# A hybrid layer with 32 experts: one TensorE loop for experts 3 to 29, the crowded-expert branch moved to the end, the biases of expert 12 in a row

## What was changed

- `LAST` becomes 30, so that TensorE's loop covers experts 3 to 29 in nine passes, and so does SyncE's. The straight period and the second loop are gone. `together` now holds for 3 to 29.
- `embeddings` stands in a branch at the head of the loop, taken in pass 3, ahead of `up` of expert 12. It now waits for VectorE's additions of expert 11, and it includes the four bias matmuls, in a row, into banks of their own. VectorE adds those four to `X2` ahead of its part of expert 12.
- The gates and what follows them on each engine now stand ahead of the crowded-expert branch; the branch ends with a second run of them. The gate products and results lie in the place of the ring that held expert 31's first piece, and the store reads them there.

```diff
-        LAST = FIRST + 8 * PERIOD
+        LAST = FIRST + 9 * PERIOD
 
         def together(n, c):
 
-            return FIRST <= n <= LAST and spot(n, c) < PLACES - 1
+            return FIRST <= n < LAST and spot(n, c) < PLACES - 1
...
+        GSIG = place(OVER[0])[:, 0:TB * D].rearrange("p (t d) -> p t d", t=TB)
+        X3_SQ = place(OVER[0])[:, TB * D:2 * TB * D].rearrange("p (t d) -> p t d", t=TB)
...
+        BIAS = (GX, ATB, 6, 7)
...
@@ sync @@
+            def store(run):
+
+                for i, (t, cols, _) in enumerate(PARTS):
+                    sp.wait_ge(S["fin_set"], len(PARTS) * run + i + 1)
+                    sp.dma_start(out[0, t * P:(t + 1) * P, cols], GSIG[:, t, cols]).then_inc(S["stored"], 16)
+
+            store(0)
             with sp.If(crowd > CAP):
...
+                store(1)
+                sp.wait_ge(S["stored"], 16 * 2 * len(PARTS))
             sp.wait_ge(S["stored"], 16 * len(PARTS))
...
@@ vector @@
-            with dve.Fori(1, ASIDE + 1) as e:
+            with dve.Fori(1, ASIDE) as e:
                 expert(M, e)
+            for q in range(4):
+                t, c = divmod(q, 2)
+                dve.wait_ge(S["bias_full"], q + 1)
+                part = X2[:, t, 512 * c:512 * (c + 1)]
+                dve.tensor_tensor(part, part, bank[BIAS[q]][:, :], ALU.add).then_inc(S["bias_add"], 1)
+            expert(M, ASIDE)
...
+            finish(0)
             with dve.If(crowd > CAP):
...
@@ tensor @@
-                    if bias_too:
-                        own = slice(E * q, E * (q + 1))
-                        pe.matmul(bank[SCATTER[q]][:, :], GT[own, t, :], BDOWN[own, :], start=True, stop=False)
...
+            def embeddings():
+
+                pe.wait_ge(M["sc_add"], 4 * ASIDE)
+                pe.wait_ge(M["xs_set"], ASIDE + 1)
+                pe.wait_ge(S["ple_in"], 32)
...
+                pe.wait_ge(S["pt_set"], 1)
...
+                pe.wait_ge(S["down_bias_in"], 16 * 4)
+                pe.wait_ge(S["gt_set"], 1)
+                pe.wait_ge(S["pp_set"], 2)
+                for q in range(4):
+                    own = slice(E * q, E * (q + 1))
+                    pe.matmul(bank[BIAS[q]][:, :], GT[own, q // 2, :], BDOWN[own, :], start=True,
+                              stop=True).then_inc(S["bias_full"], 1)
...
-            with pe.Fori(0, (ASIDE - FIRST) // PERIOD) as g:
-                period(g)
-            period((ASIDE - FIRST) // PERIOD, True)
-            with pe.Fori((ASIDE - FIRST) // PERIOD + 1, (LAST - FIRST) // PERIOD) as g:
-                period(g)
+            with pe.Fori(0, (LAST - FIRST) // PERIOD) as g:
+                with pe.If(g == (ASIDE - FIRST) // PERIOD):
+                    embeddings()
+                for j in range(FIRST, FIRST + PERIOD):
+                    n = g * PERIOD + j
+                    here = ring_piece(j, g)
+                    up(M, n, here)
+                    gather(M, n + 1)
+                    down(M, n, here)
...
+            gates()
+            with pe.If(crowd > CAP):
+                pe.wait_ge(S["pg_sig"], len(PARTS))
...
+                gates()
```

More of the change, by code:

```diff
@@ L797, in _, with gated @@
                 last.then_inc(S["xt3_late"], 1)
+            def gated(run):
+                for t in range(TB):
+                    act.wait_ge(S["x3_set"], TB * run + t + 1)
+                    act.activation(X3_SQ[:, t, :], X2[:, t, :], ACT.Square, accum_out=SSQ[:, 4 + t:5 + t]).then_inc(S["x3_sq"], 1)
+                act.wait_ge(S["x3_ms"], 2 * run + 1)
+                act.activation(RSTD[:, 4:6], SSQ[:, 4:6], ACT.Sqrt).then_inc(S["x3_root"], 1)
+                act.wait_ge(S["x3_ms"], 2 * run + 2)
+                for i, (t, cols, at) in enumerate(PARTS):
+                    act.wait_ge(S["pg_full"], len(PARTS) * run + i + 1)
+                    act.activation(GSIG[:, t, cols], bank[at][:, 0:cols.stop - cols.start], ACT.Sigmoid,
+                                   scale=RSTD[:, 4 + t:5 + t]).then_inc(S["pg_sig"], 1)
+            gated(0)
             with act.If(crowd > CAP):
@@ L801, in _ @@
                         expert(M, E + e * PASSES + j)
[L802 to L814, removed]
+                gated(1)
         @block.vector
@@ L1263, in _ @@
                         add_up(M, n)
-                dve.memset(MARK, 0.0).then_inc(S["over_done"], 1)
+                dve.wait_ge(M["sc_add"], 4 * E * (PASSES + 1))
+                for t in range(TB):
+                    dve.memset(MARK, 0.0).then_inc(S["x3_set"], 1)
+                    dve.wait_ge(S["x3_set"], TB + t + 1)
                 dve.wait_ge(S["xt3_again"], 1)
                 turned_rows(range(4)).then_inc(S["xt3_again_set"], 1)
[L1270 to L1277, removed]
+                finish(1)
         @block.tensor
@@ L1725, in down @@
                     rows = slice(HALF * c, HALF * (c + 1))
-                    if bias_too:
-                        own = slice(E * q, E * (q + 1))
-                        pe.matmul(bank[SCATTER[q]][:, :], GT[own, t, :], BDOWN[own, :], start=True, stop=False)
                     at = (SCATTER_LAST if isinstance(n, int) and n == E - 1 else SCATTER)[q]
-                    pe.matmul(bank[at][:, :], WSELT[rows, t, :], Y[rows, :], start=not bias_too,
+                    pe.matmul(bank[at][:, :], WSELT[rows, t, :], Y[rows, :], start=True,
                               stop=True).then_inc(m["sc_full"], 1)
@@ L1748, in over_piece @@
                 return arrive_at
[L1750 to L1759, removed]
-                    for t in range(TB):
[L1761 to L1764, removed]
+            def embeddings():
+                pe.wait_ge(M["sc_add"], 4 * ASIDE)
+                pe.wait_ge(M["xs_set"], ASIDE + 1)
+                pe.wait_ge(S["ple_in"], 32)
+                for k in range(PLE // P):
+                    for t in range(TB):
+                        last = pe.transpose(bank[YB][:, SEQ * k + P * t:SEQ * k + P * (t + 1)], PIN[:, t, P * k:P * (k + 1)], I)
+                last.then_inc(S["pt_full"], 1)
+                pe.wait_ge(S["gates_ready"], 1)
+                for t in range(TB):
+                    last = pe.transpose(bank[ATB][:, P * t:P * (t + 1)], GATES4[:, t, :], I)
+                last.then_inc(S["gt_full"], 1)
+                pe.wait_ge(S["pt_set"], 1)
+                for c in range(2):
@@ L1765, in embeddings @@
                     for t in range(TB):
                         for k in range(PLE // P):
[L1767 to L1768 removed]
+                            last = pe.matmul(bank[EMBED[TB * c + t]][:, :], PT_IN[:, k, P * t:P * (t + 1)],
+                                             WPP[:, k, 512 * c:512 * (c + 1)], start=(k == 0), stop=(k == PLE // P - 1))
@@ L1813, in _ @@
             down(M, E - 1, ring_piece(E - 1), bias_of_next=False)
[L1814 to L1829, removed]
             def gate(part, ks):
@@ L1845, in gate, with gates @@
                     last.then_inc(S["pg_full"], 1)
[L1847 to L1851, removed]
+            def gates():
+                for ks in (range(4), range(4, DT)):
+                    for part in range(2):
+                        gate(part, ks)
+                for part in range(2, len(PARTS)):
+                    gate(part, range(DT))
+            gates()
+            with pe.If(crowd > CAP):
+                pe.wait_ge(S["pg_sig"], len(PARTS))
+                with pe.Fori(0, E) as e:
+                    with pe.Fori(0, PASSES) as j:
+                        n = E + e * PASSES + j
+                        gather(M, n)
+                        up_bias(M, n)
+                        here = over_piece(e * PASSES + j)
+                        up(M, n, here)
+                        down(M, n, here, bias_of_next=False)
+                pe.wait_ge(S["x3_set"], 2 * TB)
+                for i in range(4):
+                    last = turn_ahead(i, True)
+                last.then_inc(S["xt3_again"], 1)
+                pe.wait_ge(S["xt3_again_set"], 1)
+                gates()
 _INS = ["x", "p", "g_mix", "w_in", "g_q", "g_k", "w_attn_branch", "a_re", "a_im", "log_dt", "b_re", "b_im", "c_re", "c_im",
```

33 lines of the change are left out of this document (14 added, 19 removed).

## What the kernel has to compute

```python
x = x + moe_swiglu(rmsnorm(x, g_ffn[i]), w_router[i], b_router[i], w_up[i], b_up[i], w_down[i], b_down[i])
ple_gate = jax.nn.sigmoid(rmsnorm(x, g_ple_gate[i]) @ w_ple_gate[i])
ple = rmsnorm(p[i] @ w_ple_proj[i], g_ple_post[i])
x = x + ple_gate * ple
```

## The kernel as it stood

| | us |
|---|---|
| median of three runs | 1180.9 (1180.46 to 1181.42) |
| the profiled execution | 1181.11 |
| its span, first to last instruction | 1179.4 |
| TensorE busy | 1121.7 (95% of the span) |
| VectorE busy | 392.1 (33%) |
| ScalarE busy | 173.0 (15%) |
| read from memory | 439.54 MB, 374 GB/s over the span |

### Its profile

How to read it: one execution, slowest core, us unless ns; L and a number is a source line. 1 busy time by engine, 2 the same in 40 slices (tenths; PEclk the granted TensorE clock), 3 DMA queues, 4 the chain that set the end, 5 groups by cost and what they waited for, 6 DMA issues and landing times.

```text
span 1179.4 us, 15723 instructions
## 1 busy us (share of the span) xinstructions
PE 1121.7 (95%) x6546; PEld 500.5 (42%) x6546; DVE 392.1 (33%) x841; ACT 173.0 (15%) x268; POOL 138.7 (12%) x163
## 2 busy tenths in 40 slices
PE   8999999999999999999999999999999998999988
PEld 4588787533333333333323333333333333333344
DVE  6547858442222232222222223222222232222222
ACT  2262012320000000000211111111111111111121
POOL 2995664300000000000000000000000000000000
PEclk9999999999999999999989999999999999999999
DMA  9932447799999999999999999999999999999980
GB/s 313 331 130 72 143 158 297 310 412 389 428 433 432 427 436 429 428 436 431 426 411 428 430 436 428 428 437 429 428 437 432 426 432 437 422 427 427 426 345 36
DMA packets 39482, 441.23 MB, mean 374 GB/s; under 512 B 9684, under 2 KB 10000, under 8 KB 22288
## 3 DMA queue, kind: packets, MB, share of 16 engines
q1 hardware_dynamic: 38224, 436.91, 88.4%
q0 software_dynamic: 1104, 3.67, 0.9%
q10 hardware_dynamic: 112, 0.02, 0.0%
HBM read 439.54 MB, written 1.05 MB: 374 GB/s over the span
## 4 chain that ended last, share of the span: by engine, by line
PE 82%; DMA 10%; DVE 6%; ACT 2%; issue 1%; DVEq 0%; SPq 0%
PE bank L1656 33%; PE bank L1712 17%; DMA ring<-in_w_up_dram 9%; PE bank L1336 7%; PE bank L1730 5%; PE bank L1351 4%; PE bank L1841 2%; PE bank L1496 2%; PE bank L1532 2%; PE bank L1504 2%; PE bank L1694 2%; DVE arena L1180 2%; DVE arena L1176 2%; DVE arena L1174 2%; ACT arena L776 1%
## 5 line engine op out<-in xcount | busy, mean ns | idle before, releaser
L1656 PE MATMUL bank<-ring,arena 128*64 128x512 f32 x2048 | 450.4, 596 | 5.8 <-DMA ring<-in_w_up_dram 5.6
L1656 PEld LDWEIGHTS bank<-ring,arena 128*64 128x64 f32 x2048 | 143.8, 137 | 306.7 <-issue 294.1
L1712 PE MATMUL bank<-ring,arena 128*64 128x512 f32 x1024 | 227.0, 595 | 15.4 <-ACT arena L776 15.0
L1198 DVE TENSOR_TENSOR arena<-arena,bank 128x512 f32<-128x512 f32 x128 | 79.8, 683 | 291.9 <-PE bank L1730 291.8
L1172 DVE TENSOR_SCALAR arena<-bank 128x512 f32<-128x512 f32 x32 | 22.1, 692 | 345.6 <-PE bank L1656 345.6
L1712 PEld LDWEIGHTS bank<-ring,arena 128*64 128x64 f32 x1024 | 71.2, 137 | 150.6 <-issue 132.0
L774 ACT ACTIVATE arena<-arena 128x512 f32<-128x512 f32 x32 | 20.2, 631 | 467.7 <-DVE arena L1172 467.7
L1336 PE MATMUL bank<-arena,ring 128*128 128x256 f32 x384 | 86.4, 382 | 0.0
L1336 PEld LDWEIGHTS bank<-arena,ring 128*128 128x128 f32 x384 | 71.8, 190 | 12.7 <-issue 3.5
L1730 PE MATMUL bank<-arena 64*128 64x512 f32 x256 | 68.8, 623 | 0.0
L1630 PEld LDWEIGHTS bank<-arena 128*128 128x128 bf16 x1488 | 45.1, 98 | 25.2 <-issue 25.2
(11 more groups left out here) (264 smaller groups left out, 772.0 us busy)
## 6 DMA issues: line engine op xcount, KB each, us to landing
ring<-in_w_up_dram SPq DMA_DIRECT2D x42, 4096.0 KB, 24.1
ring<-in_w_down_dram SPq DMA_DIRECT2D x25, 4096.0 KB, 26.1
ring<-in_w_up_dram SPq DMA_DIRECT2D x42, 2048.0 KB, 26.2
ring<-in_w_down_dram SPq DMA_DIRECT2D x13, 2048.0 KB, 36.0
ring<-in_w_in_dram SPq DMA_DIRECT2D x7, 2048.0 KB, 15.2
ring<-in_w_glu_dram SPq DMA_DIRECT2D x2, 2048.0 KB, 8.3
ring<-in_w_out_dram SPq DMA_DIRECT2D x2, 2048.0 KB, 7.9
ring<-in_w_up_dram SPq DMA_DIRECT2D x4, 1024.0 KB, 36.6
```

The lines of the kernel that those rows point to most:

```text
L1198: dve.tensor_tensor(part, part, bank[at][:, :], ALU.add).then_inc(m["sc_add"], 1)
L1656: last = pe.matmul(bank[UG + w][HALF * h:HALF * (h + 1), :].rearrange("p (m j) -> p m j", j=4), XS[:, k, :], columns[:, h, :, :], start=Fa ...
L1712: last = pe.matmul(bank[YB][HALF * c:HALF * (c + 1), :], ACTT[:, j, HALF * h:HALF * (h + 1)], piece[:, j, 512 * c:512 * (c + 1)], start=(h ...
```

## On the chip

About level: a run takes 0.26% less time than it did.

| | before | changed |
|---|---|---|
| median of the runs, us | 1181.03 (27 later ones 1180.98) | 1178.01 |
| lowest and highest of ten | 1180.17, 1181.93 | 1176.54, 1179.6 |
| profiled execution | 1181.11 | 1177.58 |
| its span | 1179.4 | 1175.8 |
| packets of TensorE's code (q8) | 34 | 22 |

The ratio is 0.9974, 95% interval 0.9965 to 0.9982: 3.0 us faster, where 3.8 were forecast.

A forecast was written before the change was run, and what follows sets the result against it. The DMA queue that loads weights was taken to bound the experts. From the profiled 1181.1 us, 2.3 (last experts) and 1.5 (skip ahead of the gates) gave 1177.3, against the median 1177.1; range 1175.6 to 1178.4, chance 0.60.

The forecast's parts named there:

- The queue bounds the experts, and new code delays it: Weight transfers during the experts: DMA queue sets the pace, each fetched packet of TensorE's code costs it 0.23 us on average.
- rival B: Weights' queue: code fetches are not what delays it, only the skip and the pairs count; 1179.1 us, chance 0.14.
- seven delays: Seven steps between weight landings, 375.2 to 1078.5 us, 0.3 to 1.1 us too long, each with a TensorE code packet.
- The condition in the loop costs nothing: Skipping the embeddings' code in eight of nine loop passes: 0 to 0.5 us on the path, taken as 0.
- Pairs make TensorE the bound of the last two experts: Experts 28 and 29 loaded in pairs: TensorE then bounds the last two experts, 2.3 us gained out of 3.5.
- The detour at expert 12: Embeddings and biases ahead of expert 12: 11.4 us in place of 20.1, biases in a row 1.0 us of it.
- None of it reaches the end: Expert 12: the detour is hidden behind the weights' queue; even 20 us of it leave 3.3 us of lead.
- The skip ahead of the gates: Crowded-expert branch between scatters and gates: its idle gap goes when the branch moves behind the gates, 1.5 us gained.
- sum of 3.8 us: Whole change: 2.3 us from the last experts plus 1.5 us from the skip ahead of the gates.
- The end: Engines skipping the branch behind the last gates and store: hidden under about 2 us, 0 to 0.5 us otherwise.
- Rival C: TensorE's loop with the embeddings is no longer held, each later pass fetches 5 packets; slower, 1185.3 us, chance 0.10.
- D: Rival: TensorE's late experts are shorter or more delays go, the +1.1 us at 375.2 too; 1174.8 us, chance 0.08.

The follow-up runs named there:

- e3: The changed kernel with TensorE's experts 3 to 29 in straight code, no loop and no condition; 1185.76 us, ratio to before 1.0036.
- e2: The changed kernel with the crowded-expert branch back ahead of the gates; 1178.86 us, ratio 0.9980 to before.
- e9: The changed kernel with the embeddings' 16 projection instructions at expert 12 done once more; 1179.01 us, ratio 0.9978.
- e6: The changed kernel with the loop ended at expert 26, experts 27 to 30 straight, 28 and 29 loaded by single transfers; 1177.69 us, ratio to before 0.9966.
- e10: The changed kernel with the embeddings' projections at expert 12 done three times more; 1191.73 us, one execution.
- e1: The kernel before with only the crowded-expert branch moved behind the gates; 1180.66 us, ratio 0.9992.
- e4: The changed kernel with the third and fourth piece of every third expert (5 to 29) loaded by two 2 MB transfers; 1178.31 us, ratio to before 0.9974.
- e5: The kernel before with only expert 12's four bias matmuls put in a row ahead of the scatters; 1180.29 us, ratio 0.9993.
- e11: The changed kernel run again, unaltered, for another profile; 1177.25 us.

## Afterwards

### Why the prediction came out as it did

1. *The queue bounds the experts, and new code delays it.* Right, with the size: 0.23 us a packet forecast, 0.23 to 0.24 in e3. The pair of expert 29 landed at 1065.0 (forecast 1065.1), and rival B is out by e2 and e3. What it missed is that the price is an average: in e3 it stands in every eighth fetch. Of its seven delays the one at 638.4 is 0.2 us in the trace, and the seven add up to 4.1 rather than 4.3 us, which moves the price to 0.21.
2. *The condition in the loop costs nothing.* Right: expert to expert it is 27.58 us from expert 2 to 3, across the first skip (301.05 to 328.63 us), as before.
3. *Pairs make TensorE the bound of the last two experts; 2.3 us gained out of 3.5.* Right for the execution without a fall of the clock at expert 29: 2.3 us. What I missed is what follows from being the bound: a wait of 2.3 us right ahead of a stretch without slack, after which the granted clock may fall. Where it does, 1.7 of the 2.3 us are lost again. e2 and e9 show it; that it makes the changed kernel's spread is argued and not shown, since its own three profiles are all of faster executions. This spread is also the likely reason why the median moved by 3.0 us and not by the 3.5 of the profiles. Pairs and a place in the loop for experts 27 to 29 were worth little by themselves: without them e6 has the same median, and expert 31's second half begins at 1120.9 there, against some 1120.4.
4. *The detour at expert 12: 11.4 us, biases 1.0 us.* 11.3 and 1.14 us. *None of it reaches the end* holds for the changed kernel and, in e9 and e10, within the cover worked out. It did not hold for the kernel before: "even 20 us of detour leave 3.3 us there, as now" took one execution's 3.3 us for all. In e1's only 0.7 us were left and the queue lost 1.9 us, and in e9 even 3.7 us did not cover one transfer. (In e4's profile the clock fell within the embeddings and the detour was 13.0 us, 40.6 against 27.6 for the expert; that one was hidden.) So part of the gain comes from the biases and embeddings, which I had put at zero: nothing in most executions, some 1.2 us in those with more time at the lower clock, by the two groups under e1. e5, with the biases alone, is 0 to 1.4 us faster and does not settle the size.
5. *The skip ahead of the gates: 1.5 us.* Right in the compared profiles, but not a constant of the branch: the same order of code had 1.50 us (before), 2.25 us (e5) and none (e2). Which packets are there when the skip comes depends on all code ahead of it; that this decides is argued from the packet in the gap of before, not shown. So the move alone was worth 0.3 to 0.9 us (e1), and that the whole came near the sum of 3.8 us is in part luck: this term was too large as a general price, and the biases, put at nothing, gave some.
6. *The end: 0 to 0.5 us for the skips there, taken as 0.* It was 0.25 in the changed kernel and 0.6 to 0.7 in e3.
7. *Rival C, the loop not held.* Did not happen, a body of about five packets stays. *D's* 1.1 us at 375.2 us did not come: another step, at 316.4, was longer by 1.5 us, and the landing near 394 us is 394.2 against 394.4. The chances for "faster" add up to 0.72 (0.60, 0.08 and half of 0.08), not 0.71.

The Trainium skill (Runtime: NRT & Kernel Launch, "Instruction fetch mechanics") says that a taken branch to code that is not held makes the engine fetch before it goes on, and that this is one reason why kernels prefer full unrolling. By that preference e3 would be the faster one. It is 7.75 us slower: this loop's body is held and the weights' queue is the bound, and here the measurement decides for the loop.

### What to carry to other kernels

Where DMA is the bound, straight code is traffic on the same engines: look for instruction packets in the steps between landings before unrolling, and keep loops whose body is held. Add up issue and time to landing for each transfer; that shows which stretch has cover and how much. Do not rely on a margin that was read from one execution, least of all a short one (e9 lost time at 3.7 us). When an edit moves the bound to TensorE, look at the waits just ahead of the new stretch, and for a gap at a skip test it in its final place, as its price moves with all code ahead of it.

### What was not expected of the hardware

- Behind a stop for weights of 0.9 to 2.3 us the granted clock fell in some executions and not in others: 32 matmuls took 8.6 to 8.8 us instead of 7.09, once behind 0.90 us (e11), and not behind 2.28 us in the changed kernel's profile at expert 29. Alternating a bias on 32 rows with a scatter on 64 also brought it down with no stop at all (before, e1); in a row they did not (e5).
- The delay that fetched code brings to the weights' queue is not spread evenly: in e3 four steps, 167 to 186 us apart, hold 6.2 us. They are those of every eighth packet, and the other fetches show nothing.
- A queue can lose time without running empty. Transfers issued 0.7 us (e1), 0.4, 1.2 and 2.3 us (e10) and 3.7 us (e9) ahead of their turn landed 1.2 to 2.1 us late; ones issued 3.3 us (before) and 3.9 us (e9) ahead did not.
- The same skip costs 0, 1.50 or 2.25 us.
